# Attention-stage matmuls of a hybrid encoder layer: dense work and scores issued as 32-column tiles

## The chip, the cores and the metric

The kernel runs on the 8 cores of one Trainium2 chip. Each core computes one of the 8 sequences of the batch, and no data passes between cores. The time is that of the slowest core, in device microseconds (us), as the median of several runs.

## What is computed

One encoder layer on x of 2048 x 1024 per core. Mixer A is windowed attention (128 neighbours each way, ALiBi penalty, a sink logit per head); mixer B is full attention with normed and rotated queries and keys. Each has 8 query heads of 64 and 2 key/value heads. Cut from the reference:

```python
h = x @ w_in
qa, ka, va, za, qb, kb, vb, zb, ga, gb = jnp.split(h, IN_OFFSETS, axis=-1)
ya = windowed_sink_attention(qa, ka, va, sink_a)
ya = (ya * jax.nn.silu(za)) @ w_proj_a
qh = axial_rope(rms_norm_heads(qb, qnorm_b), row_idx, col_idx)
kh = axial_rope(rms_norm_heads(kb, knorm_b), row_idx, col_idx)
yb = blockwise_global_attention(qh, kh, vb)
yb = (yb * jax.nn.silu(zb)) @ w_proj_b
gate_a = jax.nn.sigmoid(ga + b_gate[:D_MODEL])
gate_b = jax.nn.sigmoid(gb + b_gate[D_MODEL:])
y = (gate_a * ya + gate_b * yb) @ w_out
return layer_norm(DN_ALPHA * x + y, ln_g, ln_b)
```

## The kernel before

The program is recorded as a list of operations with the keys that each reads and writes; `Sched.emit` hands each engine its operations in the recorded order and puts semaphore waits where another engine's result is needed. So the order in which the Python code runs is the order on each engine. All matmuls but the transposes are recorded by `mm` (line 257 in the profile; L266 is `act`, L272 and L269 are the elementwise helpers, L411 the transposes).

There are three stages. First, up to about 84 us, the queries and keys of mixer B, both values and the keys of A are projected for all 16 token blocks (`s_mm`), rotated, and transposed (`s_tr`, into QB and KB). Then comes the attention stage: four windows of 512 query tokens (Q = 0 to 3), each with four B items and four A items, an item being a pair of heads c. A B item has 16 steps, one for each key block of 128; an A item has 3. Last comes the tail, which is dense work alone.

A step has scores, an exponential and PV. `Step.scores` multiplies keys and queries for the two heads of the pair: head 0 lies on rows 0 to 63 and head 1 on rows 64 to 127, so each matmul uses 64 rows, and its 128 output columns are 128 keys. The two heads go to two neighbouring PSUM banks (`self.pair + h`, pairs 0 and 2 in turn). `exp` is one ScalarE instruction over both banks, into a slot of PT. `pv` multiplies values and PT in four tiles of 128 rows and 32 columns, and `ones` multiplies a block of ones of the same shape with PT for the softmax sums. B steps go two to a batch, A steps one. For an A step the three key blocks of a window are cut into parts, 128 to 512 query columns wide.

The main loop, for batch i, records the scores and exponentials of a batch ahead (`start_batch`), then PV of batch i, then, after every four steps or at an item's end, `ones`, then dense matmuls by `pump`. Dense matmuls come from a list `fill`: projections of the inputs by WROT (gates, silu paths, the queries of A; written PS<-XT,WROT), branch projections (PS<-SZ,WR) and the output projection (PS<-WR,T), all 128 rows by 128 columns with 512 moving columns, in chains of 8 or 4 into one PSUM bank of two (6 and 7). How many go behind a batch is `share`, the dense matmuls left in the window divided by the batches left. So TensorE's order is a repetition of scores, PV, sometimes ones, and dense.

In the words below the shape of a tile is rows x columns: 128 x 128 for dense work and transposes, 64 x 128 for scores, 128 x 32 for PV and ones. Matmuls of one shape on different rows or columns of the array run side by side in this trace: the two heads of a score pair, the four tiles of PV.

Of the kernel before, what the change touches and what calls it, by code (L numbers as in the profile page):

```python
# [170 lines left out]
def build_program():  # L171
# [17 lines left out]
    with contextlib.ExitStack() as es:  # L189
# [63 lines left out]
        def pk(b, h=None):  # L253
            return [("PS", b, 0), ("PS", b, 1)] if h is None else [("PS", b, h)]

        def mm(out, lhsT, rhs, start, stop, reads, writes, skip=False):
            s.op("pe", lambda e: e.matmul(out, lhsT=lhsT, rhs=rhs, start=start, stop=stop, skip_group_check=skip),  # L257
                 reads=reads, writes=writes)

        def act(out, in_, func, reads, writes, bias=None, scale=None):  # L260
            kw = {}
            if bias is not None:
                kw["bias"] = bias
            if scale is not None:
                kw["scale"] = scale
            s.op("act", lambda e: e.activation(out=out, in_=in_, func=func, **kw), reads=reads, writes=writes)  # L266
# [189 lines left out]
        def q_wrot(gi, f, n, last):  # L456
            def one(kc):
                def go(bank):
                    if kc == 0:
                        flush(("WG", gi, f))  # L460
                    mm(PS[:, bank, :], WROT[:, gi % 2, f, kc, :], XT[:, n, kc, :], kc == 0, kc == 7,
                       [("W", gi % 2, f), ("XT", n, kc)], pk(bank))
                    if last and kc == 7:
                        load_wg(gi + 2, f)
                return go
            return [one(kc) for kc in range(8)]
# [23 lines left out]
        def add_p3(wi, o, n):  # L490
            gs = {}

            def fin_gate(w):
                def fin(bank):
                    gs[w] = next_g()
                    act(G[:, gs[w], :], PS[:, bank, :], AF.Tanh, pk(bank) + [("CVH",)], [("G", gs[w])],
                        bias=CVH[:, 8 * w + o:8 * w + o + 1], scale=0.5)
                return fin

            def fin_proj(w):  # L500
                def fin(bank):
                    gi = gs[w]
                    stt(G[:, gi, :], G[:, gi, :], 1.0, PS[:, bank, :], ALU.add, ALU.mult, pk(bank) + [("G", gi)], [("G", gi)])
                    if w == 1:
                        tt("dve", MT[:, o, :], G[:, gs[0], :], G[:, gs[1], :], ALU.add,
                           [("G", gs[0]), ("G", gs[1]), RG_T], [("MT", o)])
                return fin

            def proj_mms(w):
                wv, kw = (WPA, "WPA") if w == 0 else (WPB, "WPB")  # L510

                def one(kc):
                    def go(bank):
                        mm(PS[:, bank, :], wv[:, kc, o * 128:(o + 1) * 128], SZ[:, n % 2, 4 * w + kc, :],
                           kc == 0, kc == 3, [(kw, kc), ("SZ", 4 * w + kc, n % 2), RG_W, RG_SZ], pk(bank))
                    return go
                return [one(kc) for kc in range(4)]

            return ([(("GT", w, o, n), q_wrot(wi, 2 * w + o % 2, n, True), fin_gate(w)) for w in range(2)],
                    [(("PJ", w, o, n), proj_mms(w), fin_proj(w)) for w in range(2)])  # L520
# [38 lines left out]
        def add_wo(t):  # L559
            i, st, rg = xslot(t), t % 2, xrg(t)  # L560
            xb = XB[i]

            def mms(h):
                def one(kc):
                    def go(bank):
                        mm(PS[:, bank, :], MT[:, kc, (t % 4) * 128:(t % 4 + 1) * 128], WO[:, kc, h * 512:(h + 1) * 512],
                           kc == 0, kc == 7, [("MT", kc), ("WO", kc), RG_W, RG_T], pk(bank))
                    return go
                return [one(kc) for kc in range(8)]

            def fin(h):
                def go(bank):
                    xh = xb[:, h * 512:(h + 1) * 512]
                    stt(xh, xh, 4.0 * DN_ALPHA, PS[:, bank, :], ALU.mult, ALU.add,
                        pk(bank) + [("XB", i, h), rg], [("XB", i, h)])
                    s.op("dve", lambda e: e.bn_stats(out=STT[:, st, 6 * h:6 * h + 6], in_=xh),  # L576
                         reads=[("XB", i, h), rg], writes=[("STT", st, h)])
                    if h == 1:
                        stats()
                return go  # L580

            def stats():
                s.op("dve", lambda e: e.bn_aggr(out=MV[:, st, :], in_=STT[:, st, :]),
                     reads=[("STT", st, 0), ("STT", st, 1)], writes=[("MV", st)])
                s.op("dve", lambda e: e.tensor_scalar_add(out=SM[:, st, 0:1], in0=MV[:, st, 1:2], scalar1=16.0 * LN_EPS),  # L585
                     reads=[("MV", st)], writes=[("SM", st, 0)])
                tt("pool", SM[:, st, 1:2], SM[:, st, 0:1], NHALF[:], ALU.pow, [("SM", st, 0), ("NHALF",)], [("SM", st, 1)])
                if t in (12, 13, 15):
                    s.op("dve", lambda e: e.tensor_scalar(out=SM[:, st, 2:3], in0=MV[:, st, 0:1], scalar1=SM[:, st, 1:2],
                                                          scalar2=-1.0, op0=ALU.mult, op1=ALU.mult),  # L590
                         reads=[("MV", st), ("SM", st, 1)], writes=[("SM", st, 2)])
                if t < 15:
                    jobs.append(norm)
                else:
                    while jobs:
                        jobs.pop(0)()
                    norm()

            def part(lo, hi):
                ks = [("XB", i, h) for h in range(lo, hi)]  # L600
                return slice(512 * lo, 512 * hi), ks

            def gain(lo, hi):
                sl, ks = part(lo, hi)
                stt(xb[:, sl], xb[:, sl], MV[:, st, 0:1], LNG[:, sl], ALU.subtract, ALU.mult,
                    ks + [("MV", st), ("LNG",), rg], ks)

            def back(lo, hi):
                sl, ks = part(lo, hi)
                stt(xb[:, sl], xb[:, sl], SM[:, st, 1:2], LNB[:, sl], ALU.mult, ALU.add,  # L610
                    ks + [("SM", st, 1), ("LNB",), rg], ks)

            def scale(lo, hi):
                sl, ks = part(lo, hi)
                act(xb[:, sl], xb[:, sl], AF.Identity, ks + [("SM", st, 1), ("SM", st, 2), rg], ks,
                    bias=SM[:, st, 2:3], scale=SM[:, st, 1:2])

            def affine(eng, tab, key, op, lo, hi):
                sl, ks = part(lo, hi)
                tt(eng, xb[:, sl], xb[:, sl], tab[:, sl], op, ks + [key, rg], ks)  # L620

            def send(lo, hi):
                sl, ks = part(lo, hi)
                dma("sp", d_out[t * 128:(t + 1) * 128, sl], xb[:, sl], ks + [rg], [])

            def norm():
                if t in (12, 13):
                    scale(0, 2)
                    affine("pool", LNG, ("LNG",), ALU.mult, 0, 2)
                    later(4, shift)  # L630
                elif t < 15:
                    gain(0, 1)
                    jobs.extend([lambda: gain(1, 2), lambda: back(0, 1), store])
                else:
                    gain(0, 1)
                    scale(1, 2)
                    back(0, 1)
                    send(0, 1)
                    affine("dve", LNG, ("LNG",), ALU.mult, 1, 2)
                    affine("dve", LNB, ("LNB",), ALU.add, 1, 2)  # L640
                    send(1, 2)

            def shift():
                affine("dve", LNB, ("LNB",), ALU.add, 0, 2)
                send(0, 2)

            def store():
                back(1, 2)
                send(0, 2)
                if t in x_next:  # L650
                    later(6, lambda: load_x(x_next[t]))

            for h in range(2):
                fill.append((("WO", t, h), mms(h), fin(h)))
# [90 lines left out]
        class Step:  # L745
# [15 lines left out]
            def scores(self):  # L761
                Q, c = self.Q, self.c
                for j, a, b in self.parts:
                    for h in range(2):
# [5 lines left out]
                        else:  # L770
                            lh, rh = KA[rows, js], QA[rows, Q % 2, c, a:b]
                            rd = [("KA", j), ("QA", c, Q % 2), RG_Q[Q % 2]]
                        mm(PS[:, self.pair + h, a:b], lh, rh, True, True, rd, pk(self.pair + h))

            def exp(self):
                lo, hi, p_ = self.lo, self.hi, self.pair
# [181 lines left out]
        s_rope(14, sbk[14])  # L958
        dense_rr[0] = 1
        pump(8)  # L960
        start_batch(all_b[0][1])
        s_final(13)
        s_stat(14)
# [5 lines left out]
        for i, (w, bt) in enumerate(all_b):  # L969
# [31 lines left out]
            if i + 1 < len(all_b) and all_b[i + 1][0] != w:  # L1001
                while slow:
                    slow.pop(0)()
                window_fill(w + 1)
        quiet[0] = False
        switch(RG_Q1)
        load_x(15)
        banks[:] = [6, 7, 0, 1, 2, 3, 4, 5]
# [85 lines left out]
```

How the kernel before makes its waits and increments, by code:

```python
        def run_stream(e, engobj):  # L116
            waited = {}
            def wait(semkey, sem, val):
                if waited.get(semkey, 0) >= val:
                    return
                waited[semkey] = val
                engobj.wait_ge(sem, val)
            for o in streams[e]:
                for d in o.deps:
                    p = ops[d]
                    if p.dma:
                        wait(("d",) + p.dsem, dsems[p.dsem[0]][p.dsem[1]], p.dval)
                    elif self._need_sync(p, o):
                        wait(("e", p.eng), esem[p.eng], p.cnt)
                if o.dma:
                    sem = dsems[o.dsem[0]][o.dsem[1]]
                    if o.dval > 16:
                        wait(("d",) + o.dsem, sem, o.dval - 16)
                    o.fn(engobj).then_inc(sem, 16)
                else:
                    ins = o.fn(engobj)
                    if o.signal:
                        ins.then_inc(esem[e], 1)
            if e in DMA_POOL:
                last = {}
                for o in streams[e]:
                    if o.dma:
                        last[o.dsem] = o.dval
                for k, v in last.items():
                    wait(("d",) + k, dsems[k[0]][k[1]], v)
```

## Time and profile before

| | us |
|---|---|
| median of three runs | 644.82 (644.67 to 645.07) |
| span of the profiled execution, slowest of 8 cores (core 1) | 643.1 |
| spans of the other cores | 641.2 to 643.1 |
| TensorE matmul busy | 594.1 |
| ScalarE busy | 390.8 |
| VectorE busy | 376.0 |

The profiled execution's own time is its span from the first to the last instruction; the median of the runs is 1.7 us above it. Busy time is the time in which at least one instruction of an engine is running. A matmul's length in the trace, some 0.38 us for 512 columns, holds a tail that overlaps the next one, so a sum of lengths says nothing; what matmuls cost is read from the distance between their starts. TensorE's weight loads are listed as an engine of their own (PEld).

### The profile page before, as it was taken

Reading aid. Unit: us, or ns where it says so; the run is one execution under the profiler, and the core shown is the slowest. Engines: PE = TensorE matmul, PEld = TensorE weight load, DVE = VectorE, ACT = ScalarE, POOL = GpSimd, SP = SyncE. Lnnn points to the kernel's source line nnn. Section 1 sums busy time; section 2 is a strip of 40 time slices with the busy share of each in tenths; the row PEclk is TensorE's granted clock in tenths of the full one; section 3 lists DMA queues with packets and bytes.
Section 4 is the critical chain, followed back from the end, with each engine's and each line's share of the span. In section 5 each row is a group of like instructions: output and inputs, shape, how many; then the busy total and the mean of one; then the engine's idle time right before and its main releaser. Section 6 shows DMA issues by size and latency. Waiting matters only on the chain.

```text
span 643.1 us, 15122 instructions; the slowest of 8 cores (641.2 to 643.1 us)
## 1 busy us (share of the span) xinstructions
PE 594.1 (92%) x5128; PEld 236.4 (37%) x5128; DVE 376.0 (58%) x766; ACT 390.8 (61%) x515; POOL 124.0 (19%) x193
## 2 busy tenths in 40 slices
PE   2789988999999999999999999999999999999990
PEld 0346633333333333333333333333333333344440
DVE  3088861335566445446865766467576545698367
ACT  0056668888876576766757576757776787612210
POOL 3267733011011100101111100111011000021022
PEclk9799999999999999999999999999999999999995
DMA  8987908677146424333368146635852443158003
GB/s 123 142 141 111 142 7 150 94 109 142 20 67 110 62 45 67 51 52 54 57 108 166 27 83 110 122 50 102 204 140 34 101 65 52 17 144 172 13 8 125
DMA packets 26780, 57.72 MB, mean 90 GB/s; under 512 B 3024, under 2 KB 5200, under 8 KB 26448
## 3 DMA queue, kind: packets, MB, share of 16 engines
q0 software_dynamic: 21520, 39.36, 42.1%
q1 hardware_dynamic: 5184, 17.38, 8.5%
q8 instruction: 43, 0.70, 0.4%
q14 instruction: 33, 0.27, 0.2%
HBM read 86.65 MB, written 8.39 MB: 148 GB/s over the span
## 4 chain that ended last, share of the span: by engine, by line
PE 81%; DVE 5%; issue 5%; ACT 5%; DMA 3%; POOL 1%; DVEq 0%; ACTq 0%; POOLq 0%
PE PS L257 81%; ACT PT L266 3%; DMA SZ<-ws 2%; DMA XT<-xT 1%; DVE QB L272 1%; PE PS L411 1%; ACT G L266 1%; DVE STT L576 1%; DVE G L272 1%; DVE WR L269 0%; ACT WR L266 0%; DVE QA L272 0%; POOL T L269 0%; DVE TR L820 0%; DVE SS L394 0%
## 5 line engine op out<-in xcount | busy, mean ns | idle before, releaser
L266 ACT ACTIVATE PT<-PS 128x1024 bf16<-128x1024 f32 (+1 forms) x304 | 293.7, 1018 | 93.6 <-PE PS L257 92.6
L257 PE MATMUL PS<-XT,WROT 128*128 128x512 bf16 x896 | 219.5, 380 | 4.3 <-DVE G L272 3.4
L257 PEld LDWEIGHTS PS<-XT,WROT 128*128 128x128 bf16 x896 | 77.4, 98 | 118.1 <-issue 43.2
L276 POOL DMA_DIRECT2D WROT<-wg x100 | 53.4, 536 | 336.1 <-PE PS L257 328.1
L257 PE MATMUL PS<-PT,VX 128*32 128x512 bf16 (+3 forms) x1376 | 97.6, 358 | 1.1 <-ACT WR L266 0.9
L257 PE MATMUL PS<-QB,KB 64*128 64x512 bf16 x512 | 80.4, 381 | 5.9 <-ACT PT L266 5.3
L272 DVE SCALAR_TENSOR_TENSOR G<-G,PS 128x512 f32<-128x512 f32 x64 | 43.1, 681 | 69.1 <-PE PS L257 68.0
L266 ACT ACTIVATE G<-PS,CVH 128x512 f32<-128x512 f32 x64 | 44.1, 689 | 62.0 <-PE PS L257 62.0
L257 PE MATMUL PS<-SZ,XT 128*128 128x384 bf16 (+1 forms) x256 | 57.4, 369 | 16.7 <-DMA XT<-xT 16.4
L257 PE MATMUL PS<-SZ,WR 128*128 128x512 bf16 x256 | 64.0, 380 | 2.1 <-ACT G L266 1.7
L257 PE MATMUL PS<-WR,T 128*128 128x512 bf16 x256 | 60.7, 380 | 0.4 <-DVE T L269 0.2
L272 DVE SCALAR_TENSOR_TENSOR SZ<-G,PS 128x512 bf16<-128x512 f32 x32 | 21.9, 685 | 47.2 <-ACT G L266 25.4
L257 PE MATMUL PS<-PT,ONES 128*32 128x256 bf16 (+1 forms) x1216 | 47.1, 272 | 0.0
L257 PEld LDWEIGHTS PS<-PT,VX 128*32 128x32 bf16 x1376 | 21.3, 94 | 63.2 <-issue 63.2
L269 DVE TENSOR_TENSOR O<-PS,SZ 128x512 f32<-128x512 f32 x32 | 22.0, 688 | 37.7 <-PE PS L257 37.6
L257 PEld LDWEIGHTS PS<-QB,KB 64*128 64x128 bf16 x512 | 18.0, 94 | 63.4 <-issue 62.7
L257 PEld LDWEIGHTS PS<-SZ,XT 128*128 128x128 bf16 x256 | 24.7, 101 | 39.3 <-issue 22.6
L257 PEld LDWEIGHTS PS<-PT,ONES 128*32 128x32 bf16 x1216 | 32.0, 97 | 15.0
L269 POOL TENSOR_TENSOR WR<-WR 128x320 f32<-128x320 f32 x32 | 33.0, 1054 | 22.8 <-DVE WR L269 22.8
L269 POOL TENSOR_TENSOR SM<-SM,NHALF 128x1 f32<-128x1 f32 x16 | 12.3, 766 | 124.1 <-DVE SM L585 116.6
L269 DVE TENSOR_TENSOR WR<-PS,T 128x512 f32<-128x512 f32 (+1 forms) x64 | 26.8, 480 | 15.7 <-PE PS L257 15.7
L269 DVE TENSOR_TENSOR PT<-PT,BIASC 128x1024 bf16<-128x1024 bf16 (+1 forms) x48 | 31.1, 664 | 8.2 <-ACT PT L266 8.0
(68 smaller groups left out, 443.4 us busy)
## 6 DMA issues: line engine op xcount, KB each, us to landing
WROT<-wg POOLq DMA_DIRECT2D x100, 256.0 KB, 4.6
T<-x SPq DMA_DIRECT2D x8, 512.0 KB, 7.2
out<-T SPq DMA_DIRECT2D x8, 512.0 KB, 4.0
QB<-x SPq DMA_DIRECT2D x6, 512.0 KB, 5.8
out<-QB SPq DMA_DIRECT2D x6, 512.0 KB, 5.2
SZ<-ws POOLq DMA_DIRECT2D x8, 256.0 KB, 9.3
XT<-xT POOLq DMA_DIRECT2D x2, 1024.0 KB, 10.1
WR<-wo POOLq DMA_DIRECT2D x8, 256.0 KB, 6.4
```

Of the source, the lines that this page charges most:

```text
L257: s.op("pe", lambda e: e.matmul(out, lhsT=lhsT, rhs=rhs, start=start, stop=stop, skip_group_check=skip), reads=reads, writes=writes)
L266: s.op("act", lambda e: e.activation(out=out, in_=in_, func=func, **kw), reads=reads, writes=writes)
L269: s.op(eng, lambda e: e.tensor_tensor(out=out, in0=in0, in1=in1, op=op), reads=reads, writes=writes)
L272: s.op("dve", lambda e: e.scalar_tensor_tensor(out=out, in0=in0, scalar=scalar, in1=in1, op0=op0, op1=op1), reads=reads, writes=writes)
L276: s.op(eng, lambda e: e.dma_start(out=out, in_=in_), reads=reads, writes=writes, dma=True)
L411: s.op("pe", (lambda o_, i_: lambda e: e.transpose(o_, i_, IDENT[:]))(o_, i_), reads=[("QO", i), ("IDENT",), RG_W], writes=pk(bk))
L576: s.op("dve", lambda e: e.bn_stats(out=STT[:, st, 6 * h:6 * h + 6], in_=xh), reads=[("XB", i, h), rg], writes=[("STT", st, h)])
```

## The change

While `tiled[0]` is set, which is from the first batch of the attention stage to the end of its last, each dense matmul is recorded as four: each takes 32 columns of the stationary operand and writes 32 partitions of the same bank, with the same moving operand of 512 columns. Scores are always recorded so: four tiles of 64 rows and 32 columns for each head, eight for a pair of heads. PV and ones are as before, and the three transposes that fall into the stage stay 128 x 128. Each tile has a weight load and a matmul of its own. Order, banks and dependencies between groups are not changed.

```diff
+        tiled = [False]
+
+        def dense(out, lhsT, rhs, start, stop, reads, writes):
+            if not tiled[0]:
+                mm(out, lhsT, rhs, start, stop, reads, writes)
+                return
+            for q in range(4):
+                cols = slice(32 * q, 32 * q + 32)
+                mm(out[cols], lhsT[:, cols], rhs, start, stop, reads, writes, skip=True)
+
...
-                    mm(PS[:, bank, :], WROT[:, gi % 2, f, kc, :], XT[:, n, kc, :], kc == 0, kc == 7,
-                       [("W", gi % 2, f), ("XT", n, kc)], pk(bank))
+                    dense(PS[:, bank, :], WROT[:, gi % 2, f, kc, :], XT[:, n, kc, :], kc == 0, kc == 7,
+                          [("W", gi % 2, f), ("XT", n, kc)], pk(bank))
...
-                        mm(PS[:, self.pair + h, a:b], lh, rh, True, True, rd, pk(self.pair + h))
+                        for q in range(4):
+                            cols = slice(32 * q, 32 * q + 32)
+                            mm(PS[cols, self.pair + h, a:b], lh[:, cols], rh, True, True, rd, pk(self.pair + h), skip=True)
...
+        tiled[0] = True
         start_batch(all_b[0][1])
...
         quiet[0] = False
+        tiled[0] = False
         switch(RG_Q1)
```

The two other callers of dense work, the branch projection and the output projection, change from `mm` to `dense` in the same way.

On TensorE, in the second window of the stage, the order is this before (PT,VX is PV, PT,ONES is ones, QB,KB and QA,KA are scores; the first number is the output partitions of one matmul, then its columns, then how many in a row):

```order
L257 MATMUL PS<-XT,WROT 128x512 x8
L257 MATMUL PS<-QB,KB 128x512 x4
L257 MATMUL PS<-PT,VX 32x512 x8
L257 MATMUL PS<-PT,ONES 32x256 x16
L257 MATMUL PS<-XT,WROT 128x512 x7
L257 MATMUL PS<-QB,KB 128x512 x4
L257 MATMUL PS<-PT,VX 32x512 x8
L257 MATMUL PS<-XT,WROT 128x512 x4
L257 MATMUL PS<-SZ,WR 128x512 x3
```

and this, at the same place, in the changed kernel:

```order
L257 MATMUL PS<-XT,WROT 32x512 x32
L257 MATMUL PS<-QB,KB 32x512 x16
L257 MATMUL PS<-PT,VX 32x512 x8
L257 MATMUL PS<-PT,ONES 32x256 x16
L257 MATMUL PS<-XT,WROT 32x512 x28
L257 MATMUL PS<-QB,KB 32x512 x16
L257 MATMUL PS<-PT,VX 32x512 x8
L257 MATMUL PS<-XT,WROT 32x512 x16
L257 MATMUL PS<-SZ,WR 32x512 x12
```

Nothing has moved: every run stands where it stood, with four times the matmuls for dense work and scores, and all outputs are now 32 partitions high.

At the start of the stage, where transposes (IDENT,WR) stand between dense work and scores, TensorE has this in the changed kernel:

```order
L257 MATMUL PS<-XT,WROT 128x512 x8
L257 MATMUL PS<-QB,KB 32x512 x16
L257 MATMUL PS<-XT,WROT 32x512 x32
L421 MATMUL PS<-IDENT,WR 128x128 x5
L257 MATMUL PS<-QB,KB 32x512 x16
L257 MATMUL PS<-PT,VX 32x512 x8
L257 MATMUL PS<-XT,WROT 32x512 x32
L421 MATMUL PS<-IDENT,WR 128x128 x5
L257 MATMUL PS<-QB,KB 32x512 x16
```

Before, each of the two later dense runs and the transposes behind it had one shape; now the transposes, whose line is 421 here, stand between two other shapes.

## Rows read from the trace of the kernel before

**Rows 1.** The page, head and part 1: busy us, share, instructions.
```profile
span 643.1 us, 15122 instructions; the slowest of 8 cores (641.2 to 643.1 us)
...
PE 594.1 (92%) x5128; PEld 236.4 (37%) x5128; DVE 376.0 (58%) x766; ACT 390.8 (61%) x515; POOL 124.0 (19%) x193
```

**Rows 2.** The page, part 4: the chain that ended last, by engine.
```profile
PE 81%; DVE 5%; issue 5%; ACT 5%; DMA 3%; POOL 1%; DVEq 0%; ACTq 0%; POOLq 0%
```

**Rows 3.** Stretches: length; busy us of PE, PEld, DVE, ACT, POOL; granted clock; DMA.
```profile
103.00:150.00 47.00, 43.40 (x442) 15.03 (x438) 12.62 (x27) 39.47 (x45) 5.73 (x12) 1.00 0.79 116
...
285.00:383.00 98.00, 97.85 (x890) 36.51 (x886) 65.30 (x138) 64.45 (x73) 13.41 (x24) 1.00 0.45 77
88.00:565.00 477.00, 464.05 (x4397) 171.22 (x4394) 268.20 (x568) 340.64 (x392) 63.31 (x113) 1.00 0.47 83
```

**Rows 4.** TensorE's timeline, 300 us on: start us, length us, operation, count.
```profile
300.00 0.61 PE L257 MATMUL PS<-QB,KB 64*128 64x512 bf16 x4
300.54 0.62 PE L257 MATMUL PS<-PT,VX 128*32 128x512 bf16 x8
300.98 0.61 PE L257 MATMUL PS<-PT,ONES 128*32 128x256 bf16 x16
301.52 1.69 PE L257 MATMUL PS<-XT,WROT 128*128 128x512 bf16 x7
303.14 0.60 PE L257 MATMUL PS<-QB,KB 64*128 64x512 bf16 x4
303.68 0.62 PE L257 MATMUL PS<-PT,VX 128*32 128x512 bf16 x8
304.23 1.90 PE L257 MATMUL PS<-XT,WROT 128*128 128x512 bf16 x8
```

**Rows 5.** The same timeline, cut to one set of four PV matmuls.
```profile
300.54 0.40 PE L257 MATMUL PS<-PT,VX 128*32 128x512 bf16 x4
```

**Rows 6.** TensorE's timeline, tail: sixteen dense matmuls in a row.
```profile
568.03 3.62 PE L257 MATMUL PS<-WR,T 128*128 128x512 bf16 x16
```

**Rows 7.** TensorE's waits, 88 to 565 us: total us, times, longest us.
```profile
PE PS L257 <- ACT PT L266: 5.9, 17, 1.0
PE PS L257 <- DVE G L272: 3.8, 4, 1.6
PE PS L257 <- ACT G L266: 1.7, 3, 0.9
```

**Rows 8.** ScalarE's waits, 285 to 480 us.
```profile
ACT PT L266 <- PE PS L257: 40.5, 34, 3.3
```

**Rows 9.** TensorE's timeline, early in the attention stage.
```profile
120.31 0.39 PE L257 MATMUL PS<-QB,KB 64*128 64x512 bf16 x2
120.87 0.39 PE L257 MATMUL PS<-QB,KB 64*128 64x512 bf16 x2 [0.18 <-ACT PT L266]
```

**Rows 10.** Groups by form: busy us, mean ns of one, idle before.
```profile
L257 PE MATMUL PS<-PT,VX 128*32 128x512 bf16 x1024 | 78.8, 384 | 0.9 <-ACT WR L266 0.9
...
L257 PE MATMUL PS<-WR,T 128*128 128x512 bf16 x256 | 60.7, 380 | 0.4 <-DVE T L269 0.2 <-DVE SZ L272 0.2
...
L257 PE MATMUL PS<-PT,ONES 128*32 128x256 bf16 x1200 | 47.0, 273 | 0.0
...
L257 PEld LDWEIGHTS PS<-PT,ONES 128*32 128x32 bf16 x1216 | 32.0, 97 | 15.0
```

**Rows 11.** The page, part 3: instruction fetch: packets, MB, share of 16 DMA engines.
```profile
q8 instruction: 43, 0.70, 0.4%
```

More of the change, by code:

```diff
@@ L513, in go @@
                     def go(bank):
-                        mm(PS[:, bank, :], wv[:, kc, o * 128:(o + 1) * 128], SZ[:, n % 2, 4 * w + kc, :],
-                           kc == 0, kc == 3, [(kw, kc), ("SZ", 4 * w + kc, n % 2), RG_W, RG_SZ], pk(bank))
+                        dense(PS[:, bank, :], wv[:, kc, o * 128:(o + 1) * 128], SZ[:, n % 2, 4 * w + kc, :],
+                              kc == 0, kc == 3, [(kw, kc), ("SZ", 4 * w + kc, n % 2), RG_W, RG_SZ], pk(bank))
                     return go
@@ L565, in go @@
                     def go(bank):
-                        mm(PS[:, bank, :], MT[:, kc, (t % 4) * 128:(t % 4 + 1) * 128], WO[:, kc, h * 512:(h + 1) * 512],
-                           kc == 0, kc == 7, [("MT", kc), ("WO", kc), RG_W, RG_T], pk(bank))
+                        dense(PS[:, bank, :], MT[:, kc, (t % 4) * 128:(t % 4 + 1) * 128], WO[:, kc, h * 512:(h + 1) * 512],
+                              kc == 0, kc == 7, [("MT", kc), ("WO", kc), RG_W, RG_T], pk(bank))
                     return go
```

## Prediction

> **What bounds the kernel.** I read the page first: TensorE is busy 92% of the span, ScalarE 61%, VectorE 58% [rows 1], and the chain that ended last runs through TensorE for 81% of the span [rows 2]. Then the busy time by stretch: the attention stage lies between about 88 and 565 us, and from 285 to 383 us TensorE has work for 97.85 of 98.00 us at a granted clock of 1.00, the 2.4 GHz level, while ScalarE has 64.45 [rows 3]. In the whole stage TensorE waits for ScalarE's exponentials for 5.9 us and for VectorE's gate products for 3.8 us [rows 7], while between 285 and 480 us ScalarE waits for scores, that is for TensorE, for 40.5 us [rows 8]. So in this stage a TensorE that finishes earlier ends the kernel earlier.
>
> What TensorE does with its time is read from its timeline [rows 4]. A batch is scores (4 matmuls), PV (8), in every second batch ones (16), then some dense matmuls. The reader should compare starts, not lengths, since each length holds a tail that the next matmul overlaps. Inside one tile shape, sixteen dense matmuls of 512 columns take (3.62 - 0.38) / 15 = 0.216 us each [rows 6, 10]. Four PV matmuls of 32 columns run side by side: all four start within 0.40 - 0.384 = 0.016 us, to two decimals about 0.01 [rows 5, 10], and two such sets, from 300.54 to 300.98, take 0.44 us, 0.22 a set. A set of four ones matmuls (256 wide) takes (0.61 - 0.273 - 0.01) / 3 = 0.109 [rows 4, 10].
>
> Now the places where the shape changes [rows 4]:
> - ones to dense (128 rows x 32 columns to 128 x 128): 300.98 to 301.52 is 0.54; four sets are 0.436; 0.104 is left over.
> - PV to dense, the same pair of shapes: 303.68 to 304.23 is 0.55 against 0.432: 0.118.
> - dense to scores (128 x 128 to 64 x 128): 301.52 to 303.14 is 1.62; seven periods are 1.512; 0.108.
> - scores to PV (64 x 128 to 128 x 32): 0.54 against 0.432: 0.108.
> - PV to ones, no change of shape: 0.44 against 0.432: 0.01.
>
> So each change of shape costs about 0.1 us, whichever of rows or columns changes; without one nothing is paid. The 0.01 is a slip of the first set after a change (eight dense in 1.90 us: six periods of 0.216 and one of 0.226). A change therefore costs 0.104 + 0.01 to 0.118 - 0.01 + 0.01; I take 0.115.
>
> **The change, part by part.** *Switches removed.* Along TensorE's program order the kernel before changes shape 516 times: 176 from PV or ones to dense, 14 from dense straight to PV, 163 into scores, 163 out of them. With dense, PV and ones all 128 x 32, the first two kinds go, except the last one where the dense work becomes 128 x 128 again; new are three places where a 128 x 128 transpose stands between tiled runs. Counted along the new order 330 are left: 186 fewer, at 0.115 us, are 21.4 us.
>
> *Switches kept.* Scores become 64 x 32, and 64 rows against 128 is still a change; 322 of the 330 lie between these two shapes. No row shows that pair, but dense to scores changed only the rows before and cost 0.108, so I keep the price. The ends: nothing (a rival below), and the 0.118 of the dearest row, 322 x 0.01 = 3 us more. The Trainium skill, TensorEngine Tiling (Array Packing), Tiling Modes, lists 64 x 32 and 128 x 32 as different configurations and says that changing the mode drains the engine; by that rule the sum stays as it is here, and with free row changes it would be the rival's. The trace agrees on the pairs of shapes that it holds; this one no run shows yet.
>
> *Dense matmuls split.* 1,112 dense matmuls become 4,448. PV's four column tiles stream in one period of 0.216, as one full matmul does, so I cost the streaming at nothing; loads of 32 columns (97 ns each [rows 10]) lie under the running set as they do for ones, whose sets last only 0.109. What is added is the stagger: the fourth tile starts 0.01 after the first, and the following switch counts from the last; 163 x 0.01 = 1.6 us back. Bounds: nothing, and no running side by side at all, which PV excludes.
>
> *Score matmuls split.* 688 become 2,752, eight tiles (two row halves by four columns) instead of two. No row shows eight; the two nearest show two row halves at once (four scores in two periods) and four columns at once (PV). I take them as combining: a set stays at 0.216 and the stagger grows from two starts to eight, 6 x 0.0033 = 0.02, 163 x 0.02 = 3.3 us back. The other end is a rival below.
>
> *Instructions.* TensorE's matmuls go from 5,128 to 10,528, with one load each. Instruction fetch used 0.4% of the transfer engines [rows 11]; twice that stays small.
>
> *What hides the rest, and what is late next.* PSUM banks, waits and signals stay on the same groups of matmuls. Where ScalarE or VectorE ends a wait, the gain of the batch goes into it: between 103 and 150 us, where ScalarE is busy 39.47 of 47.00 [rows 3], the second score pair of some batches waits for an exponential (120.31 to 120.87, 0.18 of it named as ScalarE [rows 9]). I take 0.1 us off for each of the 17 such waits and the 7 on gate values [rows 7]: 24 x 0.1 = 2.4 us. Elsewhere ScalarE has the cover: 40.5 us of waiting in 34 places.
>
> The sum: 21.4 - 1.6 - 3.3 - 2.4 = 14.1 us. The profiled span is 643.1, so 629.0 after; the median of the runs is 1.7 above that span, so 644.8 - 14.1 = 630.7.
>
> **Rivals.** *Larger gain: 64 x 32 and 128 x 32 count as one shape.* Then the 322 kept switches go too, about 0.1 each, 32 us, of which I leave 28, as ScalarE's waits would absorb more: 602. Against it: dense to scores, rows alone, costs as much as the others.
>
> *Slower: the eight score tiles don't run side by side.* If the row halves go one after the other, 344 score sets take a second period: 256 x 0.216 + 32 x 0.162 + 32 x 0.109 + 24 x 0.055 (widths 512, 384, 256, 128) = 65 us, 696. It decides at 14.1 / 344 = 0.041 us a set. For it: no row shows such tiles; against it: halves and columns each run side by side alone.
>
> *Slower: TensorE is not handed matmuls fast enough.* 9,792 tiled matmuls must pass in about 477 - 14 = 463 us, 47 ns each with its load; before, 4,397 in 477 were 108 [rows 3]. That 108 is what was asked for, no limit; if it were one, the stage would take 1,058 us. The fastest row is 24 matmuls from 300.54 to 301.52, 41 ns each [rows 4]: under 47, but short. I take no cost. The change turns into a loss from 477 / 9,792 = 48.7 ns, and at 52 the kernel takes 46 more than forecast, 677. The Trainium skill, TensorE: Matmul & The Clock Gate, Part 1, gives 62 ns per matmul where the sequencer's own code decodes them; by that figure, an estimate, the stage would need 607 us and the kernel some 775, and the 41 ns burst neither confirms nor excludes it, since matmuls may have been queued.
>
> *Gain mostly lost to waits.* If ScalarE's and VectorE's waits absorb two thirds or more: 640 to 646. Against it: 97.85 busy of 98.
>
> **Chances.** Forecast 0.70 (622 to 639: from all 21.4 kept to half of it lost); larger gain 0.09; lost to waits 0.06; scores not side by side 0.08; issue 0.07. The likeliest is 630.7. The range 600 to 646 holds the first three, 0.85; the two slower ones, at 677 and above, stay out. A measurement of this kernel tells about 0.2%, 1.3 us, from no change: faster 0.70 + 0.09 + 0.02, same 0.04, slower 0.15.
>
> **What would show it.** In the timeline after: PV or ones to dense without the 0.1 us, so a batch like that from 300.00 to 303.14 takes about 0.09 less; dense sets of four at 0.216; score sets of eight at 0.216 with starts within 0.03; scores to PV still 0.1 too long; ScalarE's waits for scores shorter. The forecast fails if score sets take 0.26 or more, if sets of four drift above 0.216 after long tiled runs (issue), or if scores to PV costs nothing.

## The result and the profile after

The changed kernel takes 644.04 us (median of 12 runs) where the kernel before took 645.08 on the same chip. The ratio is 0.9968 with an interval of 0.9953 to 0.9982, so about 2 us less, where 14 were forecast. All ratios here leave out the runs in which a die was granted a lower clock, so a median over all runs can lie off its ratio.

The page of the kernel after, its head, the busy times and the queue that brings instructions (packets, MB, share of the 16 DMA engines), against [rows 1, 11]:

```profile
span 641.9 us, 25922 instructions; the slowest of 8 cores (633.9 to 641.9 us)
...
PE 583.6 (91%) x10528; PEld 268.7 (42%) x10528; DVE 376.0 (59%) x766; ACT 390.0 (61%) x515; POOL 124.1 (19%) x193
...
q8 instruction: 85, 1.39, 0.9%
```

TensorE's work did get shorter, by 10.5 us of busy time, but the span of the slowest core by 1.2 only. The view by core (span, mean granted clock) says more: before, all eight lay between 641.2 and 643.1; now they lie 8 us apart, at nearly the same clock.

```profile
core 0: 641.9 us, clock 0.985
...
core 5: 633.9 us, clock 0.988
...
core 7: 634.6 us, clock 0.986
```

First the mechanism. TensorE's timeline on core 7, the same batch as in [rows 4] (start, length, operation, count):

```profile
298.90 0.63 PE L257 MATMUL PS<-QB,KB 64*32 64x512 bf16 x16
299.45 0.61 PE L257 MATMUL PS<-PT,VX 128*32 128x512 bf16 x8
299.89 0.61 PE L257 MATMUL PS<-PT,ONES 128*32 128x256 bf16 x16
300.33 1.68 PE L257 MATMUL PS<-XT,WROT 128*32 128x512 bf16 x28
301.94 0.63 PE L257 MATMUL PS<-QB,KB 64*32 64x512 bf16 x16
```

Here the prediction holds to the hundredth. Ones to dense takes 0.44 for four sets of 0.109: nothing is left over where 0.104 was. Seven dense sets of four tiles and the change into scores take 1.61; seven periods are 1.512, so that change still costs 0.10. Sixteen score tiles and the change to PV take 0.55, two periods and 0.12. The batch takes 301.94 - 298.90 = 3.04 us, against 3.14 before; 0.09 less was forecast.

Then what was not expected. TensorE's waits between 88 and 565 us on core 0, the slowest (what it waited for: total us, times, longest), against [rows 7]:

```profile
PE PS L257 <- ACT PT L276: 7.4, 18, 1.1
PE PS L257 <- issue: 5.8, 8, 2.0
PE PS L257 <- DVE G L282: 3.6, 3, 1.7
```

The waits for ScalarE grew from 5.9 to 7.4, so they did not absorb the gain. The second line is new: an idle TensorE with "issue" as the releaser, that is, held by no semaphore, buffer or transfer that the profile shows. The cores have 2.2 to 5.8 us of it; in the kernel before, the core of [rows 7] has none, and no core has one over 0.2 us. On core 7 the largest looks so (in brackets the idle time before the row, and the releaser):

```profile
157.25 0.35 PE L257 MATMUL PS<-PT,VX 128*32 128x384 bf16 x4 [0.16 <-DVE PT L279]
157.42 0.40 PE L257 MATMUL PS<-XT,WROT 128*32 128x512 bf16 x4
159.77 0.83 PE L257 MATMUL PS<-XT,WROT 128*32 128x512 bf16 x12 [1.96 <-issue]
160.54 0.63 PE L257 MATMUL PS<-QB,KB 64*32 64x512 bf16 x16
```

The wait falls in the middle of one dense chain: four of sixteen tiles are done, the other twelve need nothing that the four did not have, and still TensorE stands for 1.96 us. Every core has one such wait of 2 to 2.5 us between 157 and 162 us, and some more elsewhere. Around them matmuls are slow too. On core 0:

```profile
162.02 1.47 PE L257 MATMUL PS<-XT,WROT 128*32 128x512 bf16 x12 [1.99 <-issue]
163.42 1.05 PE L257 MATMUL PS<-QB,KB 64*32 64x512 bf16 x16
```

Twelve dense tiles take 1.47 instead of 0.83 us, sixteen score tiles 1.05 instead of 0.63.

What the transfer engines did meanwhile on core 7, from 151.2 to 157.2 us, just before the wait (queue, packets, MB, share of the engines):

```profile
DMA packets 550, 1.51 MB, mean 252 GB/s; under 512 B 61, under 2 KB 61, under 8 KB 550
...
q0 software_dynamic: 550, 1.51, 94.2%
...
LNB<-lnb POOLq DMA_DIRECT2D x1, 512.0 KB, 7.7
```

The instruction queue, q8, is not in the list: no packet of it began in these six us. TensorE's instructions come in its packets of 16 KB, some 256 instructions each: the count of matmuls, loads and semaphore instructions rises by 10,800, from 10,965 to 21,765, and the queue's packets by 42, from 43 to 85. One packet of this stretch begins at 150.1, the next at 157.3 us. TensorE ran through what it held, stopped at 157.8, and went on at 159.8, 1.5 us after the packet had landed. Between the two packets the queue of the data loads was working off the first weights of the output projection, a block of WROT and the two tables of the layer norm (LNG and LNB, 512 KB each).

To weigh the cost over the whole stage, its length on each core is worked out from the trace (start of the first score matmul to the start of the last matmul of PV or ones):

```
us                  core 0  core 1  core 2  core 3  core 4  core 5  core 6  core 7
before               477.7   477.7   477.7   477.7   477.7   477.8   477.7   477.7
after                475.4   469.6   471.2   473.3   471.9   471.4   469.7   469.4
dense only           462.1   462.2   462.0   462.2   462.0   462.1   462.0   462.1
scores only          482.5   486.7   481.0   481.1   481.4   481.1   480.8   481.6
moving split         497.1   493.2   495.4   496.0   497.5   491.5   494.5   495.4
```

(The last three are experiments, below.) Before, the cores agree to 0.1 us. After, they differ by 6, and the kernel's time is that of the worst.

The other late waits are of the same kind. On core 0, the five of 0.5 us or more, worked out from the trace: the wait, when the packet that it ended with began and landed, how many instructions TensorE stood past 256 times the packets landed, and the busy share of the transfer engines in the 4 us before the packet began (0.48 over the stage):

```
wait, us          packet begins   lands    past 256s   engines busy
148.6 to 149.1        146.7       147.6       187          0.93
160.0 to 162.0        159.4       160.4       189          0.99
346.1 to 347.2        344.8       345.7       188          0.98
461.1 to 461.7        459.4       460.6       187          1.03
479.7 to 480.5        478.2       479.0       187          0.83
```

```profile
155.40:159.40 4.00, 3.91 (x106) 1.71 (x96) 2.59 (x5) 2.80 (x4) 0.00 (x0) 1.00 0.99 177
340.80:344.80 4.00, 4.00 (x88) 1.74 (x80) 1.87 (x3) 2.86 (x4) 0.00 (x0) 1.00 0.98 162
```

(The last two numbers of these rows, the view of stretches as in [rows 3], are the busy share of the transfer engines and GB/s; a packet counts whole in the stretch in which it begins, so the share can pass 1.) Over all kernels of this study there are 88 such waits in the stage. All 88 end 1.1 to 1.7 us after a packet landed. On cores whose trace lacks no record, 65 waits, TensorE stands at the same place each time, 187 to 189 instructions past a multiple of 256. In 73 of the 88 the transfer engines were busy for 0.80 or more of the 4 us before the packet began; in the other 15 it was less, 0.09 at the least.

### The profile page after: what moved, and what is told of

It is laid out like the page before. It is cut to its first block, busy times and chain, and to the rows that moved or that the text cites. A ratio compares the mean times of both kernels' runs of the same rounds, so it can differ in the third digit from the quotient of the medians.

```text
span 641.9 us, 25922 instructions; the slowest of 8 cores (633.9 to 641.9 us)
## 1 busy us (share of the span) xinstructions
PE 583.6 (91%) x10528; PEld 268.7 (42%) x10528; DVE 376.0 (59%) x766; ACT 390.0 (61%) x515; POOL 124.1 (19%) x193
## 4 chain that ended last, share of the span: by engine, by line
PE 80%; issue 6%; ACT 4%; DMA 4%; DVE 4%; POOL 1%; DVEq 0%; ACTq 0%; POOLq 0%
PE PS L257 80%; ACT PT L276 3%; DMA SZ<-ws 3%; DMA XT<-xT 1%; DVE QB L282 1%; PE PS L421 1%; ACT G L276 1%; DVE WR L279 1%; DVE G L282 0%; DVE STT L586 0%; DVE QA L282 0%; POOL T L279 0%; POOL WR L279 0%; POOL SM L279 0%; DVE SS L404 0%
## 5 line engine op out<-in xcount | busy, mean ns | idle before, releaser
L257 PE MATMUL PS<-XT,WROT 128*32 128x512 bf16 (+1 forms) x3176 | 223.0, 381 | 7.4 <-DVE G L282 3.6
L257 PEld LDWEIGHTS PS<-XT,WROT 128*32 128x32 bf16 (+1 forms) x3176 | 96.7, 97 | 92.3 <-issue 14.3
L257 PE MATMUL PS<-PT,VX 128*32 128x512 bf16 (+3 forms) x1376 | 99.1, 359 | 2.8 <-issue 1.6
L257 PE MATMUL PS<-QB,KB 64*32 64x512 bf16 x2048 | 84.3, 384 | 7.5 <-ACT PT L276 6.5
L257 PE MATMUL PS<-SZ,WR 128*32 128x512 bf16 (+1 forms) x832 | 64.2, 379 | 2.0 <-ACT G L276 2.0
L257 PE MATMUL PS<-WR,T 128*32 128x512 bf16 (+1 forms) x736 | 61.1, 379 | 0.7 <-DVE SZ L282 0.5
L257 PEld LDWEIGHTS PS<-QB,KB 64*32 64x32 bf16 x2048 | 21.6, 89 | 66.3 <-issue 64.8
L257 PEld LDWEIGHTS PS<-WR,T 128*32 128x32 bf16 (+1 forms) x736 | 27.1, 97 | 26.7 <-issue 1.9
L257 PEld LDWEIGHTS PS<-SZ,WR 128*32 128x32 bf16 (+1 forms) x832 | 26.8, 97 | 27.2 <-issue 3.9
```

## The experiments

Theory: TensorE runs through its instructions faster than they are delivered where the transfer engines are full, and stands until the late packet is there. Rivals: the split tiles themselves cost time (side by side, staggers), waits for ScalarE and VectorE took the gain, or so many instructions are too many for the delivery even with nothing else on the transfer engines.

**Dense work split, scores whole.** One part of the change alone, with 3,336 of the 5,400 added matmuls:

```diff
-                        for q in range(4):
-                            cols = slice(32 * q, 32 * q + 32)
-                            mm(PS[cols, self.pair + h, a:b], lh[:, cols], rh, True, True, rd, pk(self.pair + h), skip=True)
+                        mm(PS[:, self.pair + h, a:b], lh, rh, True, True, rd, pk(self.pair + h))
```

> Dense work in 32-column tiles as in the changed kernel, scores left as two 64 x 128 tiles: 8,464 matmuls instead of 10,528, the same shape changes removed. Theory, instruction supply: the 5.8 us that TensorE of the slowest core waits with no releaser in the changed kernel comes from 21,000 instructions passing where 10,000 passed; with 4,128 fewer these waits fall below 2 us on every core, the score stagger of some 3 us goes too, and the time is 630 to 634. Rival, the waits belong to the dense tiles themselves (four streams of the same moving data): waits stay at 3 to 6 us and the time is 638 to 642. Rival, waits on ScalarE took the gain: 640 to 643, with the waits on exponentials above 10 us.

Measured: 631.61 us, ratio 0.9774 (0.9755 to 0.9792). Its page, and TensorE's waits from 88 to 565 us on core 7, the first two of the list, in which no "issue" stands:

```profile
span 629.2 us, 21794 instructions; the slowest of 8 cores (626.3 to 629.2 us)
...
q8 instruction: 69, 1.13, 0.7%
```

```profile
PE PS L257 <- ACT PT L276: 7.2, 17, 1.1
PE PS L257 <- DVE G L282: 4.2, 4, 1.7
```

The stage is 462.1 us on every core, 15.6 shorter, and the cores agree again. By the prediction's terms this kernel should gain 21.4 - 1.6 - 2.4 = 17.4. So the removed changes of shape and the split of the dense work were, taken together, priced right to 2 us, and the waits for ScalarE, 7.2 us, are the same as in the changed kernel and are not where the gain went.

**Scores split, dense work whole.** The other part alone:

```diff
-        tiled[0] = True
```

> Scores in eight 64 x 32 tiles, dense work 128 x 128 as before: 7,192 matmuls, no shape change removed. Instruction supply: few waits without releaser (below 1 us), and the stagger alone costs 0.02 us at 163 places: 3 us slower than before, 648. Rival, eight tiles stream slower than two: more than 10 us slower, 655 or more.

Measured: 648.44, ratio 1.0043 (1.0025 to 1.0062). The timeline of core 7:

```profile
302.27 0.62 PE L257 MATMUL PS<-QB,KB 64*32 64x512 bf16 x16
302.82 0.62 PE L257 MATMUL PS<-PT,VX 128*32 128x512 bf16 x8
303.37 1.90 PE L257 MATMUL PS<-XT,WROT 128*128 128x512 bf16 x8
```

Sixteen score tiles and the change to PV take 0.55 us: the eight tiles of a set do run side by side, and the rival that they don't is refuted. Cores 2 to 6, without a longer wait on "issue", have a stage of 480.8 to 481.4, some 3.3 longer than before, which is the forecast's stagger term. It lies where the forecast has it: from four scores to PV the median distance grows from 535 to 555 ns, 0.02 us. Cores 1, 0 and 7 (486.7, 482.5, 481.6) had one such wait each, of 3.3, 1.6 and 0.8 us, near 468 us even here. (Many pieces of 0.2 us are another thing: core 6 of this kernel has 52 of them, 8.3 us in all, and its stage is 480.8, the same as the others'. Its trace lacks 106 of 7,192 matmuls, and the pieces stand before dense runs, where a matmul that has no record looks like idle time. Only long waits are counted as such in this study.)

The two parts together ought to give a stage of 462.1 + 3.3 = 465.4. The kernel after has 469.4 to 475.4: 4 to 10 us that neither part has alone.

**As many instructions, no 32-column tile.** Dense and score matmuls are cut into four along the moving columns instead. Each keeps its old tile, and all changes of shape come back:

```diff
-                cols = slice(32 * q, 32 * q + 32)
-                mm(out[cols], lhsT[:, cols], rhs, start, stop, reads, writes, skip=True)
+                cols = slice(128 * q, 128 * q + 128)
+                mm(out[:, cols], lhsT, rhs[:, cols], start, stop, reads, writes, skip=True)
...
-                            cols = slice(32 * q, 32 * q + 32)
-                            mm(PS[cols, self.pair + h, a:b], lh[:, cols], rh, True, True, rd, pk(self.pair + h), skip=True)
+                            cols = slice(a + w * q, a + w * q + w)
+                            mm(PS[:, self.pair + h, cols], lh, rh[:, w * q:w * q + w], True, True, rd, pk(self.pair + h), skip=True)
```

> All tiles have the shapes of the kernel before, but each dense and score matmul of the attention stage is cut into four along its moving columns (4 x 128 instead of 512): 10,528 matmuls as in the changed kernel, at the same places, and no shape change removed. Sum without any supply trouble: 128-column matmuls start 55.5 ns apart, 222 for four against 216, so 1,112 x 6 + 344 x 6 ns = 9 us slower than before, 654. Instruction supply: on top of that the waits without releaser of the changed kernel, with some 2 us near 160 us on every core, 4 to 6 us in all: 657 to 660. Rival, the waits belong to column tiles: no such waits, 654.

Measured: 663.57, ratio 1.0277 (1.0257 to 1.0298). Core 7:

```profile
157.08 0.40 PE L257 MATMUL PS<-XT,WROT 128*128 128x128 bf16 x4
160.39 1.44 PE L257 MATMUL PS<-XT,WROT 128*128 128x128 bf16 x12 [2.91 <-issue]
```

The wait stands in the same place, after four of sixteen pieces, with 2.91 us, and every core has one near 160 us. So it comes with the number of instructions and not with the 32-column tiles. The size was missed: even the shortest stage, core 5's, is 13.8 us longer than before, with 1.5 of such waits in it, so cutting along the moving columns has a price of its own that I put too low.

**Later weight blocks not loaded again.** This takes away transfers: 92 of 100 weight pieces for WROT are left out, so later projections multiply with old weights and the kernel serves for timing alone:

```diff
         def load_wg(i, f):
-            if i < len(seq):
+            if i < 2:
```

> The changed kernel without the reloads of projection weights: only the first two of the 25 weight groups are loaded, and the later projections use what lies there, so 92 of 100 weight transfers are left out. If the waits without releaser come from instruction fetches that stand behind these transfers, they go: below 1.5 us on every core and the time 632 to 634. If they come from where the fetch is asked for in the program, the 2 us near 160 us stay on every core and the time is 638 to 642.

Measured: 637.89, ratio 0.9882 (0.9861 to 0.9903), so 3.9 us above the top of what I expected. The wait near 160 us is gone on every core; on core 7 one of the same size stands earlier (on the others such waits stand between 114 and 131 us):

```profile
115.57 0.61 PE L257 MATMUL PS<-XT,WROT 128*32 128x512 bf16 x7 [2.11 <-issue]
```

With the blocks of WROT gone, the loads behind them in POOL's list, the output weights and the two tables, start earlier: from 109 to 116 us the trace shows them in flight, with a median of 18 us to landing. The pile moved, and the wait with it; after 131 us no core has one of 0.5 us or more. The theory's place held; my count of what would be left did not.

**The two tables loaded in the second window.** Same transfers, another time:

```diff
                 background(lambda: load_x(2))
+                later(6, lambda: dma("pool", LNG[:], d_lng, [], [("LNG",)]))
+                later(14, lambda: dma("pool", LNB[:], d_lnb, [], [("LNB",)]))
...
-            slow.append(lambda: dma("pool", LNG[:], d_lng, [], [("LNG",)]))
-            slow.append(lambda: dma("pool", LNB[:], d_lnb, [], [("LNB",)]))
```

> The changed kernel with the two 512 KB loads of the layer-norm tables taken out of the pile of transfers at 149 to 151 us and issued in the second window, some 200 and 220 us in, on their own. Theory, instruction fetches standing behind transfers: the packet that began at 157.3 to 159.4 us begins before 156, the 2.0 to 2.5 us wait near 160 us is gone on every core, and the rest stays: 638 to 641. Rival, the wait comes from the program's place alone (the A steps pass instructions too fast for any fetch): the wait near 160 us stays and the time is 643 to 645.

Measured: 642.78, ratio 0.9944 (0.9924 to 0.9963). TensorE's waits on core 7 from 153 to 170 us:

```profile
PE PS L257 <- ACT PT L276: 0.3, 1, 0.3
PE PS L257 <- issue: 0.2, 1, 0.2
```

Of 2.0 us on "issue" in this stretch 0.2 are left. On every core the packet that begins between 155 and 158 us now comes 4.5 to 6.0 us after the one before it; in the changed kernel the packet that follows these loads comes 7.2 to 8.3 us after. So these loads made it late. On core 1, though, the packet before that one is late (9.0 us, behind reloads of WROT and output weights), and TensorE stands for 2.3 us at 153: the wait came earlier and did not go. The whole gained less than expected, since each core keeps 0.9 to 3.3 us of such waits, and 0.9944 against the changed kernel's 0.9968 is not clear of noise.

**The same move with the dense work alone split, and in the kernel before.** Two controls with the same edit, the first on the dense-only kernel, the second on the kernel before:

> Dense work alone in 32-column tiles, and the layer-norm tables loaded later as well. There is no wait without releaser left in that kernel to take away, so the move brings nothing: 631 to 632. Rival, the move is good in itself (fewer transfers while the first window runs): 629 or less.

> The kernel before with the layer-norm tables loaded later, as the control of the two runs with that move. It has no wait without releaser, so all theories expect no change: 644.5 to 645.5. If it gains more than 1 us, the move is good for another reason.

Measured: 630.26, ratio 0.9779 (0.9758 to 0.9800), against 0.9774 without the move; and 645.81, ratio 1.0002 (0.9988 to 1.0015). So no gain of the move by itself is seen where TensorE has fewer instructions. That there was no wait left in the dense-only kernel did not hold, however: with the move, core 0 of the profiled execution (stage 466.5, the others 462.0 to 462.7) has two long ones, of 1.8 us at 201 and 1.9 at 459 us.

**A scores whole, B scores split.** This leaves out the added instructions only where most pass in a us, in the short A steps:

```diff
+                        if self.kind == "A":
+                            mm(PS[:, self.pair + h, a:b], lh, rh, True, True, rd, pk(self.pair + h))
+                            continue
                         for q in range(4):
```

> The changed kernel with the scores of A steps left as 64 x 128 tiles, those of B steps in eight: 528 fewer matmuls, all of them in A steps, where the wait near 160 us stands; no transfer is moved. Theory, rate of instructions against a late packet: the packet is as late as before, but fewer instructions pass meanwhile, so the wait near 160 us falls from 2.0 to 2.5 us to 1 us or less; the stagger of 44 A steps, 0.9 us, goes too: 640 to 642. Rival, the transfers alone decide: the wait stays at 2 us or more, 643.

Measured: 648.13, with a ratio of 0.9917 (0.9893 to 0.9942), about 640, as expected. The waits on core 7 from 153 to 170 us, with the tables loaded where the changed kernel loads them:

```profile
PE PS L257 <- ACT PT L276: 0.6, 2, 0.3
PE PS L257 <- DVE PT L279: 0.2, 1, 0.2
```

No "issue" is left there on this core, although on the eight cores the packet that follows the tables still comes 6.1 to 7.7 us after the one before it. Other places keep 0.2 to 2.3 us per core; the largest, 2.0 us, ends at 144.9 on core 6. The ratio rests on two runs.

**No reload, tables moved, and the slow list at half its pace.** All that was found, together, to see whether the waits go altogether (the tables are moved by the same lines as above; the weights are old again):

```diff
-            if i < len(seq):
+            if i < 2:
...
-            elif slow:
+            elif slow and now[0] % 2 == 0:
```

> The changed kernel, all 10,528 matmuls, with few transfers in the way: the reloads of 23 of 25 weight groups left out (later projections use old weights), the layer-norm tables loaded in the second window, and the other loads of the first window issued at every second tick at most. Theory, late instruction packets behind transfers: hardly any wait without releaser is left (under 1 us a core), and the time is that of dense work alone in tiles plus the measured 3 us of the score stagger: 634 to 636.5. Rival, 21,000 instructions are too many for the fetch by themselves: waits of 2 us and more stay in the A steps near 155 us, 637.5 or more.

Measured: 640.85, ratio 0.9927 (0.9898 to 0.9956), above the expected range. The waits of core 7 from 88 to 130 us, and then from 130 to 565:

```profile
PE PS L257 <- ACT PT L276: 4.6, 10, 1.1
PE PS L257 <- issue: 1.9, 2, 1.4
```

```profile
PE PS L257 <- DVE G L282: 4.2, 4, 1.7
PE PS L257 <- ACT PT L276: 2.6, 8, 0.5
```

The edit did not do what it was made for. It gives the loads other places in the program, and in the kernel with the tables moved alone POOL, which issues them, comes to the first of them when TensorE has freed a block of WROT. Here there are no such blocks to wait for, and POOL runs ahead. The first table's load, above with the tables moved alone, below in this kernel, both on core 7:

```profile
207.23 0.53 POOL L286 DMA_DIRECT2D WROT<-wg  x1 [2.36 <-PE PS L257]
207.75 0.54 POOL L286 DMA_DIRECT2D LNG<-lng  x1
```

```profile
106.36 0.53 POOL L286 DMA_DIRECT2D LNG<-lng  x1 [0.73 <-DMA WR<-wpb]
```

On all cores the tables are issued between 106 and 120 us and land by 127 to 137, in the same pile as the output weights and as without the move, and there the waits stand. So this run does not show what spread loads would give, and its missed range refutes nothing: the pile was still there. What comes behind the pile, in this kernel and in the one without reloads, does show something. On core 7 of this kernel, from 136 to 565 us, the transfer engines are busy for 0.10:

```profile
136.00:565.00 429.00, 418.76 (x8933) 189.24 (x8926) 263.67 (x558) 302.30 (x346) 8.13 (x11) 1.00 0.10 32
```

After 136 us no core of either kernel has a wait on "issue" over 0.2 us. From the first PV of the 28th batch (at 155 to 164 us in these two) to the start of the last matmul of PV or ones the cores take, worked out from the trace:

```
us                       fastest core   slowest core
before                      404.7          404.7
dense only                  390.4          390.5
scores only                 407.2          413.3
after                       396.3          401.4
no reload                   392.8          393.0
last experiment             392.8          393.2
```

The dense work alone is 14.3 shorter than before, the scores alone some 2.9 longer on cores without a long wait there (407.2 to 407.9), so the two parts together ought to take 404.7 - 14.3 + 2.9 = 393.3. Without the loads they do, on all eight cores of both kernels, with all 10,528 matmuls in place. That many instructions are not too many by themselves. What else kept this kernel's time up is the start of the stage, as late as 88.5 us on one core.

**What the four cases show together.** On core 7, two successive packets of the instruction queue around 155 us, and what TensorE passed in the meantime. Instructions are the matmuls and loads that start between the two:

```
                    first   next    apart   instructions   256 last   long wait on issue
before              142.4   157.5   15.1        316          12.2       none
dense only          150.8   159.0    8.2        295           7.1       none
after               150.1   157.3    7.2        312           5.9       1.96
after, tables moved 152.3   157.6    5.3        244           5.6       none
```

The reader is to compare "apart" with "256 last", the time in which TensorE passes 256 instructions at the rate of that stretch (in the kernel after 312 in 7.2 us, 43 per us, a wait of 0.8 for the packet before included). There the packets were 7.2 apart, TensorE passed 256 in 5.9, ran out and stood. In the kernel before the packet is late as well, and in the dense-only kernel too, but there TensorE still had instructions in hand, how many the table does not tell. With the tables elsewhere the packet is in time. The lateness is old; the change made it cost something.

## Why the prediction was wrong

**Removing changes of shape** (186 at 0.115, 21.4 us, less 1.6 and 2.4): right in kind, and nearly right in sum. The dense-only kernel gains 15.6 of stage where these terms give 17.4. Distance by distance on core 7, against before, PV to dense is shorter by 0.107 us, ones to dense by 0.106, dense to PV by 0.104 (medians); with 0.3 given back at three transposes they make 19.5 us for the 21.4. The stagger of the dense sets, 1.6, is not seen: dense to scores has the same median as before. Instead the distances in front of scores and PV grew by 3.9 in all, at some places only, where 2.4 were put off for waits. So part of this sum's nearness is errors that cancel.

**Changes kept**: right. Scores to PV and dense to scores still cost 0.10 to 0.12; the rival that 64 x 32 and 128 x 32 count as one shape is refuted. The Trainium skill, TensorEngine Tiling (Array Packing), Tiling Modes, has them as different configurations, and the trace after agrees, with 0.10 us at such a change.

**Score matmuls split**: right. 3.3 us were forecast and 3.3 measured by the scores alone; eight tiles run side by side.

**Waits for ScalarE and VectorE**: right in kind. ScalarE's went from 5.9 to 7.4 on the slowest core. The rival that waits take most of the gain names about the time that was measured (640 to 646), but for a cause that the trace does not show; that 644.0 lies in its range, and so in the wide one of 600 to 646, is luck.

**Instructions**: this is the step that failed. It reads "Instruction fetch used 0.4% of the transfer engines; twice that stays small" and prices twice the instructions at nothing. The share did stay small, 0.9%. But the share was the wrong measure. What counts is when a packet gets its turn: behind 1.5 MB of loads it begins 7.2 us after the one before, and TensorE, which now empties one in 5.9, waits. In a term of the sum it is the 4 to 10 us by which the stage of each core lies above 465.4; 2.2 to 5.8 of it, half or more on each core, is idle time with the name "issue". The rest has no name in the waits; matmuls around them are slower, but how much of the rest that is was not taken apart. On the slowest core: a stage of 477.7 - 465.4 = 12.3 us less (14.1 forecast), 10.0 of it given back, and a start of the stage that is 1.4 later: 0.9 us are left, which is its 642.8 before and 641.9 after.

**The rival on delivery** named the right engine and weighed it as a mean rate: 47 ns per matmul asked for, 48.7 the point from which it decides. The mean was not the limit: core 7 passes 9,792 tiled matmuls in 469.4 us, 48 ns each, with 3.7 us of waits in it, and in the last experiment 8,933 between 136 and 565 us, also 48 ns each, with none; sixteen ones matmuls take 0.44, 27 ns each. The 62 ns that the Trainium skill, TensorE: Matmul & The Clock Gate, Part 1, gives for matmuls that the sequencer's own code decodes are not what this kernel pays: by them, an estimate, the stage would have taken 607 us. The limit is a moment, not a mean, and the view that would have shown it was at hand: the packets of the instruction queue in time, beside the loads.

## What to carry to other kernels

Before multiplying an engine's instructions, count how many pass in a us where they are densest, and look at when the packets of its instruction queue begin beside the largest piles of loads; a packet that comes late and costs nothing now is what will be waited for. Where making shapes equal saves 0.1 us each time, do it for those matmuls alone whose split removes changes: dense work split and scores left whole takes 631.6 us (ratio 0.9774), against 644.0 with both (0.9968) and 645.1 with neither, since splitting the scores removes no change of shape and adds 4,128 instructions to the stream (2,064 matmuls and as many loads).

## What the hardware showed that was not expected

- A late instruction packet costs 0.5 to 3.3 us at once, always at the same place, the end of what was delivered, and TensorE goes on 1.1 to 1.7 us after it has landed (88 waits). The matmuls around it are up to 1.8 times as long (1.47 against 0.83 us for twelve).
- The cores, which run the same program, lose different amounts (2.2 to 5.8 us of named waits), and some waits of core 0 stand at 347, 462 and 480 us, far from the pile of the first window; there too the transfer engines were full just before. The trace shows when a packet begins and not when it was asked for, so why one core gets it in time and another doesn't stays open, as do the 15 waits of 88 with less busy engines.
- The stage starts anywhere from 80 to 88 us, against 82.4 to 84.4 before. It is not a matter of split scores: with the scores alone split it starts at 81.9 to 83.1, with the dense work alone and the tables moved at 82.9 to 87.3. In the last experiment the latest core (88.5) waits 18.4 us for its input XT in the first 81 us at a granted clock of 0.94, the earliest (81.0) 12.9 us at 1.00. What sets these was not settled; no run took it apart.
